# Third projections: seven block products for eight in seven of 16 pairs of weight groups

### Which function is being tuned?

```python
D_MODEL, SEQ, C_WIDTH = 2048, 256, 1024
h = rms_norm(x, norm_g[l])                 # (1, 256, 2048)
proj = h @ w_in[l]
(aq, ak, av, az, iq, ik, iw, bcq, bckv, bkpe, bz, cq, cz, gates) = jnp.split(proj, IN_OFFSETS, axis=-1)
...
cq = rms_norm(cq.reshape(bsz, seq, C_HEADS, C_HEAD_DIM), c_q_norm_g[l])
o_c = memory_attention(cq, ck, cv).reshape(bsz, seq, C_WIDTH)
u = jnp.stack([o_a * jax.nn.silu(az), o_b * jax.nn.silu(bz), o_c * jax.nn.silu(cz)], axis=2)
```

### What was edited?

In pairs 5, 6, 7 and 12 to 15 of the 16 pairs of groups, the eight block products of 2 token halves x 2 k tiles x 2 chunks are replaced by seven (Strassen's form in Winograd's variant), each in its three matmuls. For this, two chunks are now worked on together, in eight PSUM banks, and their groups alternate in the stream's order. GpSimd makes four sums of blocks of the left operand once (SUMR) and, for each of the seven pairs, four sums of weight blocks: t1, which takes the place of one block in RAW, and the three in TX. ScalarE and VectorE make high and low parts of these too. At the end of each pair of chunks ScalarE copies one bank and VectorE puts the four output blocks together in eight additions. The two additions of the bias tables on VectorE move from steps 26 and 28 to 20 and 22. The declarations of the new semaphores are left out of the diff.

```diff
--- before.py
+++ after.py
@@ -207,6 +207,14 @@
         ROWS = sb("ROWS", [P, T, D], F32, at_pa)
         MEMR = sb("MEMR", [P, T, D], F32, at_pa + 16 * KB)
         HROWS = sb("HROWS", [P, KT // 2, S], F32, at_pa + 24 * KB)
+        HBLK = HROWS[:].rearrange("p (q e) (t s) -> p q e t s", e=2, t=T)
+        TX = sb("TX", [P, 3, CH], F32, at_pa)
+        SUMH = sb("SUMH", [P, 4, 4, P], F32R, at_pa + 8 * KB)
+        SUML = sb("SUML", [P, 4, 4, P], F32R, at_pa + 16 * KB)
+        SUMR = sb("SUMR", [P, 4, 4, P], F32, at_u0)
+        TXH = sb("TXH", [P, 2, 3, CH], F32R, at_x)
+        TXL = sb("TXL", [P, 2, 3, CH], F32R, at_u0)
+        ZU = [sb(f"ZU{n}", [P, CH], F32, at) for n, at in enumerate((at_x + 12 * KB, at_x + 14 * KB, at_pa + 32 * KB, at_pa + 34 * KB))]
         MEMT = sb("MEMT", [P, KT, 2, S], F32R, at_pb)
         MEMX = sb("MEMX", [P, KT, S], F32, at_pa)
         MQKV = sb("MQKV", [P, T, 3 * W], F32, at_pb)
...
@@ -442,6 +462,18 @@
 
             return range(2 * p - 18, 2 * p - 16) if 9 <= p < 13 else ()
 
+        SEVENS = (5, 6, 7, 12, 13, 14, 15)
+        FIRST7 = (5, 4)
+        M1, M2, M3, M4, M5, M6, M7, C22 = range(8)
+        own = 2 * (PROD0["c_proj"] % 2)
+        other = 2 - own
+        BANKS = [{M2: own, M4: own + 1, M3: 4, C22: 5, M1: 6, M6: 7, M7: other, M5: other + 1},
+                 {M2: own, M4: 6, M3: 7, C22: other, M1: own + 1, M6: 4, M7: 5, M5: other + 1}]
+
+        def seven_of(j):
+
+            return SEVENS.index(j // 2) if 0 <= j < 4 * GD and j // 2 in SEVENS else None
+
         TURNED = NCH - 1
         DVE_MEM0 = 3
         POOL_SPLITS = NCH * GW + 1
@@ -462,7 +494,22 @@
                 for c in ((), (1,), (), (2, 3))[g]:
                     cols = slice(c * CH, (c + 1) * CH)
                     sp.dma_start(X[:, :, cols], rows(x_in)[:, :, cols]).then_inc(x_first[c], 16)
-            with sp.Fori(1, GROUPS // RING) as r:
+            c0 = GROUP0["c_proj"]
+            assert c0 % RING == 0
+            with sp.Fori(1, c0 // RING) as r:
+                for s in range(RING):
+                    sp.wait_ge(lo_split, r * RING + (s + 1 - RING))
+                    load(None, ds(r * RING + s, 1), s)
+            for j in range(4 * GD):
+                if seven_of(j - RING) is not None:
+                    sp.wait_ge(tx_made, seven_of(j - RING) + 1)
+                sp.wait_ge(lo_split, c0 + j + 1 - RING)
+                u, q, c = j // (2 * GD), j // 2 % GD, j % 2
+                load(None, ds(c0 + (2 * u + c) * GD + q, 1), j % RING)
+            for j in range(4 * GD - RING, 4 * GD):
+                if j % 2 and seven_of(j) is not None:
+                    sp.wait_ge(tx_made, seven_of(j) + 1)
+            with sp.Fori((c0 + 4 * GD) // RING, GROUPS // RING) as r:
                 for s in range(RING):
                     sp.wait_ge(lo_split, r * RING + (s + 1 - RING))
                     load(None, ds(r * RING + s, 1), s)
@@ -580,6 +627,28 @@
             low_splits("mem0", DVE_MEM0, GD)
             rstd(2, norm_ms, norm_rstd, 4)
             rstd(2, norm_ms, norm_rstd, 5, MST[:, 0, 0])
+
+
+            hold(rows_scaled, 1)
+            a11, a12, a21, a22 = [HBLK[:, :, e, t, :] for t in range(T) for e in range(2)]
+            s1, s2, s3, s4 = [SUMR[:, n] for n in range(4)]
+            link(pool.tensor_tensor(s1, a21, a22, ALU.add))
+            link(pool.tensor_tensor(s2, s1, a11, ALU.subtract))
+            pool.tensor_tensor(s3, a11, a21, ALU.subtract)
+            pool.tensor_tensor(s4, a12, s2, ALU.subtract).then_inc(sums_made, 1)
+            for s, pos in enumerate(SEVENS):
+                g = At(GROUP0["c_proj"])
+                a, b = g.slot(2 * pos), g.slot(2 * pos + 1)
+                hold(raw_landed[a], g.turn(2 * pos) * 16 + 16)
+                hold(raw_landed[b], g.turn(2 * pos + 1) * 16 + 16)
+                if s:
+                    hold(tx_lo, s)
+                b11, b21, b12, b22 = RAW[:, a, 0], RAW[:, a, 1], RAW[:, b, 0], RAW[:, b, 1]
+                link(pool.tensor_tensor(TX[:, 2], b22, b12, ALU.subtract))
+                pool.tensor_tensor(b12, b12, b11, ALU.subtract).then_inc(t1_made, 1)
+                hold(t1_made, s + 1)
+                link(pool.tensor_tensor(TX[:, 0], b22, b12, ALU.subtract))
+                pool.tensor_tensor(TX[:, 1], b21, TX[:, 0], ALU.subtract).then_inc(tx_made, 1)
 
 
             hold(x_stored, 16 * NCH)
@@ -1001,8 +1070,75 @@
                     pe.wait_ge(tr_lo, TR["h3"] + 2 * p + 2)
                 if p == GD - 1:
                     pe.sem_inc(tr_done, HALF)
-            products("c_proj", [(GD, HT)] * 2, 0, None, h3_rest)
-            product_loop("c_proj", 2, [(GD, HT)] * 2, first=1)
+            gc, nc0 = At(GROUP0["c_proj"]), PROD0["c_proj"]
+
+            def block_products(o, hi, lo, bh, bl, start, stop):
+                pe.matmul(o, hi, bh, start=start, stop=False)
+                pe.matmul(o, hi, bl, start=False, stop=False)
+                return pe.matmul(o, lo, bh, start=False, stop=stop)
+
+            def eight(u, q, j):
+
+                for c, outs in enumerate(((M2, M4), (M3, C22))):
+                    def body(slot):
+                        for kk in range(GK):
+                            k = q * GK + kk
+                            for t in range(T):
+                                cols = slice(t * P, (t + 1) * P)
+                                ins = block_products(PS[:, BANKS[u][outs[t]], :], HT[:, k, 0, cols], HT[:, k, 1, cols],
+                                                     WH[:, slot, kk], WL[:, slot, kk], k == 0,
+                                                     outs[t] == C22 and k == GK * FIRST7[u] - 1)
+                        return ins
+                    group(gc, j + c, body)
+
+            def seven(u, q, j, s):
+
+                a, b = gc.slot(j), gc.slot(j + 1)
+                last = q == GD - 1
+                blk = lambda k, t: (HT[:, k, 0, t * P:(t + 1) * P], HT[:, k, 1, t * P:(t + 1) * P])
+                sums = lambda n: (SUMH[:, n, q - 4, :], SUML[:, n, q - 4, :])
+                wide = lambda slot, kk: (WH[:, slot, kk], WL[:, slot, kk])
+                extra = lambda n: (TXH[:, s % 2, n], TXL[:, s % 2, n])
+                k = GK * q
+                parts = {M1: (blk(k, 0), wide(a, 0)), M2: (blk(k + 1, 0), wide(a, 1)), M3: (sums(3), wide(b, 1)),
+                         M4: (blk(k + 1, 1), extra(1)), M5: (sums(0), wide(b, 0)), M6: (sums(1), extra(0)), M7: (sums(2), extra(2))}
+                for m in (M1, M6, M2, M7, M5, M3, M4) if last else (M1, M2, M5, M3, M6, M7, M4):
+                    if m == M1:
+                        pe.wait_ge(lo_split, gc.count(j + 1))
+                    if m == M5:
+                        pe.wait_ge(lo_split, gc.count(j + 2))
+                    if m == M6:
+                        pe.wait_ge(tx_lo, s + 1)
+                    (hi, lo), (bh, bl) = parts[m]
+                    ins = block_products(PS[:, BANKS[u][m], :], hi, lo, bh, bl, m in (M1, M5, M6, M7) and q == FIRST7[u], last)
+                    if m in (M2, M3):
+                        ins.then_inc(group_used, 1)
+                    if m == M4:
+                        ins.then_inc(tx_used, 1)
+                    if last and m not in (M2, M3, M4):
+                        ins.then_inc(seven_done, 1)
+
+            for u in range(2):
+                for q in range(GD):
+                    j = u * 2 * GD + 2 * q
+                    if q == 0:
+                        if u == 0:
+                            pe.wait_ge(prod_free, nc0 + 1)
+                            pe.wait_ge(tr_lo, TR["h3"] + HALF)
+                        else:
+                            pe.wait_ge(combined, 3)
+                    if u == 0:
+                        h3_rest(q)
+                    if q < FIRST7[u]:
+                        eight(u, q, j)
+                    else:
+                        if q == FIRST7[u]:
+                            pe.wait_ge(sums_lo, 1)
+                            if u == 0:
+                                pe.wait_ge(prod_free, nc0 + 2)
+                            else:
+                                pe.wait_ge(combined, 8)
+                        seven(u, q, j, SEVENS.index(j // 2))
 
             def c_step(i, p):
                 H = At(C0, i, 1)
@@ -1525,10 +1661,26 @@
             act.wait_ge(x_stored, 16 * NCH)
             for p in range(4 * GD):
                 g = At(GROUP0["c_proj"])
+                s = seven_of(p + RING) if p % 2 else None
+                if s is not None:
+                    act.wait_ge(t1_made, s + 1)
                 split(g, p + RING)
                 if p < 3:
                     turned_hi(2, (10 + 2 * p, 11 + 2 * p), "norm2")
-                evacuations("c_proj", g, 0, p, 4, lambda c: PB[:, :, c:c + CH])
+                if p == 6:
+                    act.wait_ge(sums_made, 1)
+                    act.activation(SUMH[:], SUMR[:], ACT.Copy).then_inc(sums_hi, 1)
```

(74 more changed lines are left out.)

### What does the profiler show before the change?

One profiled execution on the slowest core, in us unless ns is written; L12 is line 12 of the kernel. 1 busy time (PEld: TensorE's weight loads), 2 busy tenths in 40 slices (PEclk: granted clock), 3 DMA queues, 4 the chain that ended last, 5 costly groups with the idle time before them and its releaser, 6 DMA issues.

```text
span 2406.0 us, 34105 instructions
## 1 busy us (share of the span) xinstructions
PE 2399.3 (100%) x10821; PEld 1982.0 (82%) x10821; DVE 1835.9 (76%) x2616; ACT 1234.9 (51%) x1589; POOL 322.1 (13%) x281
## 2 busy tenths in 40 slices
PE   9999999999999999999999999999999999999999
PEld 7888888888888888888888888888887888888887
DVE  5467679897888988888888897577766876587584
ACT  5445454555455444444444455455556555655443
POOL 0021242244210000000000000011101100521050
PEclk9999999999999999999999999999999999999999
DMA  7555555576755655656566657965554545555665
GB/s 272 192 186 180 176 177 174 186 246 223 228 187 185 203 194 192 193 192 192 188 194 195 197 187 215 235 202 184 173 185 159 183 166 177 179 168 167 226 193 166
DMA packets 134827, 464.25 MB, mean 193 GB/s; under 512 B 14544, under 2 KB 21328, under 8 KB 134112
## 3 DMA queue, kind: packets, MB, share of 16 engines
q1 hardware_dynamic: 122464, 443.08, 57.4%
q10 hardware_dynamic: 12256, 20.15, 2.7%
q0 software_dynamic: 32, 0.03, 0.0%
HBM read 455.87 MB, written 7.34 MB: 193 GB/s over the span
## 4 chain that ended last, share of the span: by engine, by line
PE 96%; DVE 2%; issue 1%; ACT 1%; DMA 0%; DVEq 0%; ACTq 0%; SPq 0%
PE PS L680 21%; PE PS L682 21%; PE PS L681 21%; PE PS L928 7%; PE PS L927 7%; PE PS L929 7%; PE PS L948 3%; PE PS L949 3%; PE PS L947 3%; DVE WL L1715 1%; DVE PT L1831 1%; PE PS L796 1%; PE PS L765 1%; PE PS L721 0%; DMA X<-x_in 0%
## 5 line engine op out<-in xcount | busy, mean ns | idle before, releaser
L1161 ACT ACTIVATE WH<-RAW 128x1024 fp32r<-128x1024 f32 x841 | 888.6, 1060 | 1089.9 <-PE PS L682 678.3
L1715 DVE TENSOR_TENSOR WL<-RAW,WH 128x1024 fp32r<-128x1024 f32 x811 | 1019.0, 1265 | 488.2 <-ACT WH L1161 477.9
L680 PE MATMUL PS<-WH,HT 128*128 128x512 f32 (+1 forms) x1816 | 716.8, 395 | 0.2
L682 PE MATMUL PS<-WH,HT 128*128 128x512 f32 (+1 forms) x1816 | 706.3, 389 | 0.0
L681 PE MATMUL PS<-WL,HT 128*128 128x512 f32 (+1 forms) x1816 | 705.3, 388 | 0.0
L680 PEld LDWEIGHTS PS<-WH,HT 128*128 128x128 f32 x1816 | 341.0, 188 | 73.0 <-issue 4.9
L682 PEld LDWEIGHTS PS<-WH,HT 128*128 128x128 f32 x1816 | 340.8, 188 | 70.9
L681 PEld LDWEIGHTS PS<-WL,HT 128*128 128x128 f32 x1816 | 341.2, 188 | 67.5
L927 PE MATMUL PS<-WH,HT 128*128 128x512 f32 x704 | 274.0, 389 | 0.0
L929 PE MATMUL PS<-WH,HT 128*128 128x512 f32 x704 | 273.9, 389 | 0.0
L928 PE MATMUL PS<-WL,HT 128*128 128x512 f32 x704 | 273.9, 389 | 0.0
(11 more groups left out here) (318 smaller groups left out, 2330.3 us busy)
## 6 DMA issues: line engine op xcount, KB each, us to landing
RAW<-w_stream SPq DMA_DIRECT2D x841, 512.0 KB, 3.7
bias_scratch<-BE ACTq DMA_DIRECT2D x12, 256.0 KB, 4.1
MEMR<-mem_in ACTq DMA_DIRECT2D x1, 2048.0 KB, 9.7
X<-x_in ACTq DMA_DIRECT2D x4, 512.0 KB, 5.0
x_scratch<-X ACTq DMA_DIRECT2D x4, 512.0 KB, 5.4
X<-x_scratch ACTq DMA_DIRECT2D x1, 2048.0 KB, 11.3
out<-X ACTq DMA_DIRECT2D x8, 256.0 KB, 3.2
X<-x_in SPq DMA_DIRECT2D x3, 512.0 KB, 9.1
```

What stands on the lines that cost most here:

```text
L680: pe.matmul(o, hi, WH[:, slot, kk, 0:cols], start=k == 0, stop=False)
L682: ins = pe.matmul(o, lo, WH[:, slot, kk, 0:cols], start=False, stop=k == nq * GK - 1)
L1161: act.activation(WH[:, g.slot(j)], RAW[:, g.slot(j)], ACT.Copy).then_inc(hi_split, 1)
L1715: dve.tensor_tensor(WL[:, s], RAW[:, s], WH[:, s].bitcast(F32), ALU.subtract).then_inc(lo_split, 1)
```

### How fast was the old version?

| | |
|---|---|
| median of 3 runs | 2407.79 us |
| lowest, highest | 2407.64 us, 8654.22 us |
| the profiled execution | 2407.77 us |
| its span in the trace | 2406.0 us |
| TensorE (PE) busy | 2399.3 us, 100% |
| VectorE (DVE) busy | 1835.9 us, 76% |
| ScalarE (ACT) busy | 1234.9 us, 51% |
| GpSimd (POOL) busy | 322.1 us, 13% |
| granted TensorE clock | 1.0 |
| DMA | 464.25 MB, mean 193 GB/s |
| chain that ended last | PE 96%, DVE 2%, issue 1%, ACT 1% |

### Faster or slower?

New time over old: 1.0183, so slower.

The changed kernel takes 2451.25 us (median of 6 runs, 2450.68 to 2453.52) against 2407.72 us before. The ratio is 1.0183, with a 95% interval of 1.0173 to 1.0193: 43.5 us slower, where 13 us had been forecast. Of the kernel before, two of six executions took 4058 and 8654 us and the other four lie within 0.4 us of each other; the median does not hang on the two.

What follows compares the result with a forecast made beforehand. The prediction took the kernel to be bound by TensorE. Its terms, -4.8 us of matmuls, +8.7 of waits in the first half and +10.1 in the second, summed to +14 us: 2421 us, range 2409 to 2433.

Steps and rivals of the forecast that it cites:

- The saving of 21 matmuls, -4.8 us: On TensorE in the projection: three matmuls fewer in each of seven pairs, 21 x 0.227 us, all on the chain.
- A serial loop through one TX buffer: Preparing each pair on GpSimd, ScalarE, VectorE takes 8.9 us against TensorE's 4.76; halves end 8.7 and about 10 us later.
- GpSimd's four operations at 5.0 us together: In each pair's preparation: t1 and three sums of 512 columns, at 1.29 us each, cost about 5.0 us.
- The first pair of each run is prepared ahead: At the start of each run of three or four seven-product pairs: first pair prepared ahead, later ones not; no wait counted.
- The clock: On TensorE: every matmul of 512 columns was priced at 0.227 us; no term for a slower clock.
- VectorE's combination of the seven products into the four output blocks hides behind the next groups: At the end of each pair of chunks: the final combination by VectorE hides behind the next groups, with no time added.

### Why was the prediction right or wrong?

The prediction forecast 2421 us, slower by 13 us, and 2451.25 us was measured, slower by 43.5 us. The direction was right, and so was the serial preparation of a pair as the thing to wait for, but it made less than a third of what came. Three steps failed: a turn of that preparation was priced too low, the first pair's wait was put at nothing, and so was the clock.

**The main cause.** GpSimd's sums of weight blocks were not made at TensorE's pace. A seven-product pair takes 4.8 us of matmuls. Its preparation is four sums on GpSimd into one buffer (TX), their rounding on ScalarE and their low part on VectorE, after which GpSimd may begin the next pair; such a turn took 10.6 to 12.0 us in the trace. With GpSimd's sums left out for six of the seven pairs and all else kept, the kernel took 2415.0 us, so 36.2 of the 43.5 us hang on them. In the changed projection TensorE lost 34.8 us in eight gaps and a further 12.7 us to wider spacing of its matmuls, most of it at half clock.

**The saving of 21 matmuls, -4.8 us: right.** With the sums left out, the projection holds the wait before the first pair and little else, and takes 5.8 us more than before: -4.8, a wait of 7.7 us and 2.8 us of wider spacing, mostly at half clock behind that wait. The kernel as a whole was 7.5 us above the kernel before. Of the other 1.7 us the trace shows 1.1 behind the projection, 0.8 of it at the first matmul that reads its turned queries; the rest stays open.

**A serial loop through one TX buffer: right, but mis-sized.** The prediction made a turn 8.9 us, with GpSimd's four operations at 5.0 us together, and waits of 18.8 us out of it. (Three later pairs at 4.1 us too late each would be 12.4 us in the second run, where it put 10.1 without showing how.) Measured were turns of 10.6 to 12.0 us, and waits of 27.1 us behind the first one. The handoffs, ScalarE's 1.49 us (forecast 1.6) and VectorE's 1.76 us came out nearly as forecast; GpSimd's sums took 1.3 us alone and 1.9 to 2.6 us where VectorE worked beside them. The prediction priced the two engines as if they never met. Its length for 512 columns, 1.29 us, was the mean of four operations in the kernel before, three of 1.1 us and one of 1.85 us, so it held the effect already, and it is luck that it came near the 1.28 us of an undisturbed sum. Two of the four, each with VectorE's instruction beside it (rows of two timelines of the kernel before):

```profile
2071.21 1.09 POOL L655 TENSOR_TENSOR BQK<-BQK,PARAM 128x512 f32<-128x512 f32 x1 [0.19 <-POOL BQK L651]
2071.80 1.58 DVE L1715 TENSOR_TENSOR WL<-RAW,WH 128x1024 fp32r<-128x1024 f32 x1 [1.26 <-ACT WH L1161]
...
2086.77 1.28 DVE L1715 TENSOR_TENSOR WL<-RAW,WH 128x1024 fp32r<-128x1024 f32 x1 [2.86 <-ACT WH L1161]
2087.15 1.85 POOL L655 TENSOR_TENSOR BQK<-BQK,PARAM 128x512 f32<-128x512 f32 x1 [0.18 <-POOL BQK L651]
```

Each time the one that began second is stretched: VectorE's took 1.58 us and not 1.28, then GpSimd's 1.85 us and not 1.09.

With VectorE's low parts of the weight groups cut to 16 of 512 columns, and nothing else changed, a turn was 9.2 to 11.1 us and the kernel 10.5 us faster. With two TX buffers alone a turn was 6.4 to 10.5 us, as VectorE then stretched 22 of GpSimd's 32 operations and not 17, and the kernel was 10.7 us faster; with both, a turn was 6.9 to 8.4 us and the kernel took 2429.9 us. So neither is the whole cause, and even undisturbed GpSimd's four sums and their handoffs, 4 x 1.28 and 3 x 0.18 or 5.7 us as an estimate, exceed the 4.8 us of matmuls.

**"The first pair of each run is prepared ahead": wrong for the first run.** The prediction counted no wait there. TensorE waited 7.7 us, for the low part of the left operand's sums (SUML). That chain starts only when VectorE has scaled the last rows (1522.7 us). It goes through GpSimd's four sums, which took 9.3 us and not the 5.1 of four times 1.28 (4.37 and 2.05 us for the first two, beside VectorE's work), then the first two sums of weights, ScalarE's and VectorE's parts of the weight group that had to wait for them, and VectorE's 2048 columns of SUML, 3.34 us, which ended at 1540.7 us. From the kernel after, GpSimd's first two sums and TensorE's first matmul behind the wait:

```profile
1522.88 4.37 POOL L635 TENSOR_TENSOR SUMR<-HROWS 128x512 f32<-128x512 f32 x1 [41.55 <-DVE HROWS L2396]
1527.43 2.05 POOL L636 TENSOR_TENSOR SUMR<-SUMR,HROWS 128x512 f32<-128x512 f32 x1 [0.18 <-POOL SUMR L635]
...
1540.77 0.77 PE L1076 MATMUL PS<-WH,HT 128*128 128x512 f32 x1 [7.54 <-issue]
```

Ahead of the first pair of the second run TensorE did not wait. A kernel with one seven-product pair at the end of each half, and so nothing to queue for, also took 2420.6 us, 13 us more than before: from the landing of the pair's second group its preparation took 11.3 us, longer than the ring of four groups leaves.

**The clock: left out.** The prediction counted TensorE's idle time and priced every matmul at 0.227 us. After the waits the granted clock stood at 1.2 GHz for a time and matmuls came every 0.43 us; of the loss 12.7 us is wider spacing, most of it of this kind, more than a quarter of the whole.

Put together: 27.1 us of later waits where 18.8 were forecast, 7.7 us of a first wait and 12.7 us of slow matmuls where none were; 8.3 + 7.7 + 12.7 = 28.7 of the 30 us by which the forecast fell short.

**VectorE's combination of the seven products into the four output blocks hides behind the next groups: nearly right.** TensorE waited for it 0.3 us at the next projection's start with the sums left out, and 2.3 us in the kernel with one pair in each half.

### What carries over to other kernels?

Before a second engine is given work that TensorE must wait for, compare the whole turn of its preparation, handoffs included, with TensorE's time for the same unit: seven products for eight save 0.68 us of a pair and here need 10.75 us of preparation in 4.8.

### What did the runs show of the hardware?

GpSimd and VectorE shut each other out when both read two tensors from SBUF, and in both directions. A GpSimd sum of 128x512 takes 1.26 to 1.30 us alone, in each of the five kernels whose sums were compared one by one. All 17 that took longer in the changed kernel (1.9 to 4.4 us) overlapped a VectorE instruction with two inputs in SBUF. From the kernel after, groups of instructions by shape between 1505 and 1640 us (busy us, mean ns | idle before):

```profile
L651 POOL TENSOR_TENSOR TX<-RAW,TX 128x512 f32<-128x512 f32 x7 | 14.8, 2115 | 1.2 <-POOL TX L650 1.2
...
L2413 DVE TENSOR_TENSOR BIAS<-BIAS,BIASL 128x1536 f32<-128x1536 f32 x2 | 5.7, 2845 | 0.0
```

VectorE's addition of 1536 columns took 1.75 us before, when GpSimd was idle, and 2.85 us here; its 2048 columns of SUML took 3.34 us here and 2.28 us in the kernel with one pair in each half, where GpSimd stood idle at that time:

```profile
1536.13 2.28 DVE L2403 TENSOR_TENSOR SUML<-SUMR,SUMH 128x2048 fp32r<-128x2048 f32 x1
```

The Trainium skill ("SBUF — State Buffer", section "SBUF: two separate sides") states that a VectorE instruction with two SBUF inputs and a GpSimd instruction that reads SBUF exclude each other, and that the one that starts first keeps the other out for the whole of its instruction. By that rule, a GpSimd operation that begins under a running VectorE instruction ends about its own length after that instruction; the trace nearly agrees: two such sums of the kernel after ended 1.13 and 1.15 us after VectorE's, against 1.28 us alone.
